# Dilated attention: queries and keys of half of the tokens in one 512-column projection step

### What does this kernel compute?

```python
def rmsnorm(x, g):
    xf = x.astype(f32)
    y = xf * lax.rsqrt(jnp.mean(xf * xf, axis=-1, keepdims=True) + NORM_EPS)
    return (y * g.astype(f32)).astype(x.dtype)

def dilated_window_attention(x, pos, w_in, q_gain, k_gain, w_out):
    B, S, _ = x.shape                      # 1, 256
    q, k, v = jnp.split(x @ w_in, 3, axis=-1)   # w_in: 1024 x 9216
    shp = (B, S, A_GROUPS * A_HEADS, A_HEAD_DIM)
    q = rope(rmsnorm(q.reshape(shp), q_gain), pos)
    k = rope(rmsnorm(k.reshape(shp), k_gain), pos)
    v = v.reshape(shp)
...
        o, lse = _dilated_band(q[:, :, sl], k[:, :, sl], v[:, :, sl], window, dilation)
...
    return o.reshape(B, S, A_HEADS * A_HEAD_DIM) @ w_out
```

### What was edited?

Queries and keys of a group are loaded as one pair of chunks: each chunk holds four of the eight blocks of 128 inputs, and 512 columns (256 of queries beside 256 of keys, in two DMAs). The step that computed queries of all 256 tokens now computes queries and keys of the first 128 tokens, and the step that computed keys does the second 128; both steps read both chunks, and the first chunk is released half-way through the second step, the second chunk at its end. The value step between groups stays as it was. The bank's two halves are now queries and keys in place of two halves of the tokens, so norms, rotation tables and the copy after the turn take their tables and destinations by that. The order of all instructions on ScalarE, VectorE and GpSimd, the splitting of chunks among them, is as before.

```diff
@@ load_weights
+        if tag == "pair":
+            at = nn // 2
+            self.sp.e.dma_start(dst[:, :, 0:at], src[0].rearrange("(k p) n -> p k n", p=128)).then_inc(*self.raws[c % NRAW].up((c, "left")))
+            self.sp.e.dma_start(dst[:, :, at:nn], src[1].rearrange("(k p) n -> p k n", p=128)).then_inc(*self.raws[c % NRAW].up(c))
+            return
@@ dilated_pe
+        pair = []
+
+        def queries_keys(hs, g):
+            cols = [slice(c + g * 1024 + hs * 256, c + g * 1024 + hs * 256 + 256) for c in (0, 3072)]
+            return [self.pe_chunk([w_in[k0 * 128:k0 * 128 + 512, n] for n in cols], 4, 512, "pair") for k0 in (0, 4)]
+
+        def part(tb, j, b, done):
+            c, wh, wl = pair[j]
+            xs = slice(tb * 128, tb * 128 + 128)
+            for k in range(4):
+                kt = 4 * j + k
+                pe.wait_ge(self.lo, c)
+                pe.wait_ge(self.xl, ("dil", kt))
+                if kt == 0:
+                    self.pe_bank(b)
+                m = self.mm3(PS[:, b, :], (self.XH[1][:, kt, xs], self.XL[1][:, kt, xs]), (wh[:, k, :], wl[:, k, :]), kt == 0, kt == KT - 1)
+            if tb:
+                m.then_inc(*self.lin.up(c))
+            elif j:
+                m.then_inc(*self.firsts.up(done))
+
         def proj(hs, i):
             g, kind = divmod(i, 3)
-            c0 = kind * 3072 + g * 1024 + hs * 256
             b = i % 2
-            self.pe_tokens(w_in[:, c0:c0 + 256], "dil", 1, b, 256, ("dil", hs, i))
-            self.empties([b], (self.evac, ("dil", "v", hs, g)) if kind == 2 else (self.emptied, ("dil", kind, hs, g)))
+            if kind == 2:
+                c0 = 6144 + g * 1024 + hs * 256
+                self.pe_tokens(w_in[:, c0:c0 + 256], "dil", 1, b, 256, ("dil", hs, i))
+                self.empties([b], (self.evac, ("dil", "v", hs, g)))
+                return
+            if kind == 0:
+                pair[:] = queries_keys(hs, g)
+            for j in range(2):
+                part(kind, j, b, ("dil", hs, i))
+            if kind:
+                self.lin.name(("dil", hs, i))
+            self.empties([b], (self.emptied, ("dil", kind, hs, g)))
...
@@ dilated_act
-            act.wait_ge(self.lin, ("dil", hs, i))
+            act.wait_ge(self.lin if kind else self.firsts, ("dil", hs, i))
...
-            act.e.activation(self.aQK[hs % 2][kind][:, g, :], PS[:, b, :], ACT.Copy).then_inc(*self.evac.up(("dil", kind, hs, g)))
+            dst = self.aQKT[hs % 2][:, :, g, :].rearrange("p w (x t) -> p w x t", x=2)[:, :, :, 128 * kind:128 * kind + 128]
+            act.e.activation(dst, PS[:, b, :].rearrange("p (w x t) -> p w x t", w=2, x=2), ACT.Copy).then_inc(*self.evac.up(("dil", kind, hs, g)))
@@ dilated_dve, dilated_pool
-            C, Sn = self.tA[kind]
+            C = self.tAB[:, :, 0, 64 * kind:64 * kind + 64]
...
-                pool.e.tensor_tensor(two(rs), two(rs), tr(4), ALU.mult).then_inc(*self.norm.up(("dil", hs, i)))
+                pool.e.tensor_tensor(rs, rs, tr(4 + kind), ALU.mult).then_inc(*self.norm.up(("dil", hs, i)))
```

More of the change, by code:

```diff
@@ L145 @@
     "lo", "r_dve", "col", "xl", "mean", "diag", "rstd", "gated", "prod", "res", "maxed", "rotated", "emptied", "o_done", "v_step", "y_dve", "mod",
-    "ones", "sq", "powd", "mul", "hl", "p_step", "norm",
+    "firsts", "ones", "sq", "powd", "mul", "hl", "p_step", "norm",
 ]
@@ L167, in __init__ @@
         self.v_step, self.y_dve, self.mod = s["v_step"], s["y_dve"], s["mod"]
+        self.firsts = s["firsts"]
         self.ones, self.sq, self.powd, self.mul, self.hl = s["ones"], s["sq"], s["powd"], s["mul"], s["hl"]
@@ L266, in phase_views @@
         self.aV = [v(H, 1536 * i, [128, 1536]).rearrange("p (g c) -> p g c", g=3) for i in range(2)]
-        self.aQK = [[v(H, 3072 + 1536 * (2 * i + w), [128, 1536]).rearrange("p (g c) -> p g c", g=3) for w in range(2)] for i in range(2)]
+        self.aQKT = [v(H, 3072 + 3072 * i, [128, 3072]).rearrange("p (w g c) -> p w g c", w=2, g=3) for i in range(2)]
+        self.aQK = [[t[:, w] for w in range(2)] for t in self.aQKT]
         self.aSM = [v(H, 9216 + 768 * i, [128, 768]) for i in range(2)]
@@ L325, in phase_views @@
         self.tA = [[TAB[:, 256 * w + 128 * x:256 * w + 128 * x + 128].rearrange("p (b d) -> p b d", b=2) for x in range(2)] for w in range(2)]
+        self.tAB = TAB[:, 0:512].rearrange("p (w x c) -> p w x c", w=2, x=2)
         self.tB = [[TAB[:, 512 + 192 * w:512 + 192 * w + 192].rearrange("p (b d) -> p b d", b=2),
@@ L1248, in turn @@
             self.pe_bank(b)
[L1249 to L1252, removed]
+            for o in range(0, 512, 128):
+                m = self.tr(PS[:, b, o:o + 128], QR[kind][:, o:o + 128])
             m.then_inc(*self.turned.up(("dil", kind, hs, g)))
@@ L1545, in dilated_pool @@
         f = lambda t: t.rearrange("p (b h d) -> p b h d", b=2, h=4)
-        two = lambda t: t.rearrange("p (b h) -> p b h", b=2)
-        tr = lambda a: self.TR[:, a:a + 2].unsqueeze(2).to_broadcast([128, 2, 4])
+        tr = lambda a: self.TR[:, a:a + 1].to_broadcast([128, 8])
         emptied = None
@@ L1557, in dilated_pool @@
                 pool.wait_ge(self.powd, ("dil", "square"))
-                pool.e.tensor_tensor(two(ss), two(ss), tr(6), ALU.mult).then_inc(*self.p_step.up(key("ss")))
+                pool.e.tensor_tensor(ss, ss, tr(6 + kind), ALU.mult).then_inc(*self.p_step.up(key("ss")))
                 pool.wait_ge(self.p_step, key("ss"))
@@ L1566, in dilated_pool @@
                 pool.wait_ge(self.p_step, key("pow"))
-                pool.e.tensor_tensor(two(rs), two(rs), tr(4), ALU.mult).then_inc(*self.norm.up(("dil", hs, i)))
-                C, Sn = self.tA[kind]
+                pool.e.tensor_tensor(rs, rs, tr(4 + kind), ALU.mult).then_inc(*self.norm.up(("dil", hs, i)))
+                Sn = self.tAB[:, :, 1, 64 * kind:64 * kind + 64]
                 x, q = f(XR[kind]), f(QR[kind])
```

### Where does the old version spend its time?

How to read it: one execution, slowest core, us unless ns; L and a number is a source line. 1 busy time by engine, 2 the same in 40 slices (tenths; PEclk the granted TensorE clock), 3 DMA queues, 4 the chain that set the end, 5 groups by cost and what they waited for, 6 DMA issues and landing times.

```text
span 2322.8 us, 38495 instructions
## 1 busy us (share of the span) xinstructions
PE 2262.3 (97%) x17039; PEld 2064.6 (89%) x17039; DVE 1206.5 (52%) x1456; ACT 982.4 (42%) x1182; POOL 521.0 (22%) x445
## 2 busy tenths in 40 slices
PE   9999899999999999999999999999999999999999
PEld 9999899988999999767999977798888888778999
DVE  5645565656555655466655446462132265565444
ACT  4433354444443444355444356443313234554442
POOL 3112544331220221221222121002202210241221
PEclk9999999999999999999999999999999999999999
DMA  8555443355556555698555311123233232214552
GB/s 278 175 175 163 141 139 127 123 173 186 181 176 192 176 182 181 222 325 313 176 185 175 128 46 37 37 91 109 91 102 98 91 122 91 73 55 154 184 186 77
DMA packets 205248, 344.77 MB, mean 148 GB/s; under 512 B 8845, under 2 KB 69498, under 8 KB 205082
## 3 DMA queue, kind: packets, MB, share of 16 engines
q1 hardware_dynamic: 205082, 342.31, 44.9%
HBM read 341.24 MB, written 1.05 MB: 147 GB/s over the span
## 4 chain that ended last, share of the span: by engine, by line
PE 81%; DVE 6%; POOL 6%; ACT 3%; issue 1%; DMA 1%; SPq 0%; DVEq 0%; POOLq 0%; ACTq 0%
PE PS L472 79%; PE PS L488 3%; POOL small L1565 1%; DVE WL L458 1%; ACT WH L442 1%; POOL small L1563 1%; POOL TMP L1574 1%; POOL small L1558 1%; DVE TMP L1487 1%; DVE small L1465 1%; DVE XL L647 1%; DMA raw<-in_b_w_out 0%; POOL TMP L1575 0%; DVE TMP L1492 0%; POOL TMP L2861 0%
## 5 line engine op out<-in xcount | busy, mean ns | idle before, releaser
L458 DVE TENSOR_TENSOR WL<-raw,WH 128x2048 fp32r<-128x2048 f32 (+2 forms) x281 | 656.6, 2347 | 660.4 <-ACT WH L442 660.4
L472 PE MATMUL PS<-XH,WH 128*128 128x256 f32 (+1 forms) x2368 | 696.6, 294 | 6.3 <-DVE WL L458 3.3
L472 PE MATMUL PS<-XH,WL 128*128 128x256 f32 (+1 forms) x2368 | 693.9, 293 | 0.0
L472 PE MATMUL PS<-XL,WH 128*128 128x256 f32 (+1 forms) x2368 | 693.9, 293 | 0.0
L442 ACT ACTIVATE WH<-raw 128x2048 fp32r<-128x2048 f32 (+2 forms) x281 | 519.5, 1859 | 336.8 <-PE PS L472 330.5
L472 PEld LDWEIGHTS PS<-XH,WH 128*128 128x128 f32 x2368 | 453.4, 191 | 18.3 <-issue 4.1
L472 PEld LDWEIGHTS PS<-XL,WH 128*128 128x128 f32 x2368 | 453.6, 192 | 8.9
L472 PEld LDWEIGHTS PS<-XH,WL 128*128 128x128 f32 x2368 | 453.5, 192 | 8.8
L472 PE MATMUL PS<-WH,XH 128*128 128x256 f32 (+2 forms) x944 | 282.9, 300 | 13.8 <-DVE TMP L1487 8.5
L472 PE MATMUL PS<-WL,XH 128*128 128x256 f32 (+2 forms) x944 | 275.6, 292 | 0.0
L472 PE MATMUL PS<-WH,XL 128*128 128x256 f32 (+2 forms) x944 | 275.5, 292 | 0.0
(11 more groups left out here) (258 smaller groups left out, 2581.6 us busy)
## 6 DMA issues: line engine op xcount, KB each, us to landing
raw<-in_ffn_w_in SPq DMA_DIRECT2D x88, 1024.0 KB, 5.2
raw<-in_w_mod SPq DMA_DIRECT2D x48, 1024.0 KB, 7.0
raw<-in_ffn_w_out SPq DMA_DIRECT2D x40, 1024.0 KB, 5.0
raw<-in_a_w_in SPq DMA_DIRECT2D x36, 1024.0 KB, 5.0
raw<-in_w_mlp_in SPq DMA_DIRECT2D x32, 1024.0 KB, 5.6
raw<-in_w_mlp_out SPq DMA_DIRECT2D x32, 1024.0 KB, 5.0
raw<-in_gla_w_in SPq DMA_DIRECT2D x12, 1024.0 KB, 5.7
raw<-in_attn_w_qkv SPq DMA_DIRECT2D x6, 1024.0 KB, 5.1
```

The costliest lines, as they stand in the source:

```text
L458: dve.e.tensor_tensor(self.WL[j % NRAW][:, 0:nk * nn], self.raw[j % NRAW][:, 0:nk * nn], wh.bitcast(F32), ALU.subtract).then_inc(*self.lo. ...
L472: return self.pe.e.matmul(out, l, r, start=start, stop=stop, skip_group_check=skip)
```

### How long did it take before?

| | |
|---|---|
| time, median of 3 | 2322.83 us |
| the profiled execution's own time / its span | 2324.07 us / 2322.8 us |
| TensorE busy | 2262.3 us (97%) |
| VectorE, ScalarE, GpSimd busy | 1206.5, 982.4, 521.0 us |
| TensorE's granted clock, mean | 0.994 |
| the 21 query and key norms in the stretch from 215 to 470 us: GpSimd's power, line 1565 | 1.64 us each |
| TensorE's waits from 386 to 462 us (a steady set): on VectorE line 1487, ScalarE lines 1421 and 1394 | 0.7, 0.4 and 0.4 us in total |

### Faster or slower?

Run time stayed within half a per cent, up by 0.47%.

The changed kernel takes 2333.33 us (median of 4 runs, 2331.52 to 2336.47) against 2322.73 us (2322.5 to 2322.99): a ratio of 1.0047, with a 95% interval of 1.0033 to 1.006. It is slower. The profiled execution has its own time of 2331.52 us and a span of 2330.2 us.

What follows compares the result with a forecast made beforehand. It took TensorE's projections and the serial query and key norms to bound the dilated stage by turns. Losses of 5 us around the first set and 5 us in steady sets, less about 2 of slack, gave 2331 us (2320 to 2338).

Steps and rivals of the forecast that it cites:

- Wide products start 0.227 us apart, so a query or key step takes 5.45 us for 6.0: Query and key steps on TensorE: 24 wide matmuls each, 0.3 to 0.5 us less, 7 to 12 us over 24 steps.
- a part of the gain hides behind the norm chain: Dilated stage: the serial norm chains hide part of the 7 to 12 us of TensorE time saved.
- In the third group of a steady set TensorE stands 3 us: Third group's query step, steady sets: second chunk wanted at 407.9, ready at 411.0, so 3 us of standing.
- The loss of a set, near 1.8 us in the prediction: Each of three steady sets: the standing less 1.2 us of shorter steps loses near 1.8 us, 5 us in all.
- The second group of a steady set, and its first, lose little: Steady sets: splits done at 458.8 (second group) and 434.8 (first) cost these groups' query steps little.
- The first set loses about 5 us: 1.6 in each of two groups, and as much at the next set's first step: First set and next set's first step: TensorE waits for the second chunk's split, about 5 us, all on the chain.
- About 2 us go into slack: Whole sum: slack takes up part of the 10 us loss, about 2 us.
- the strongest case for the other side: Stalls fall into waits already there, half of the shorter steps stays, near 2317 us; faster by over 0.2% had 0.14.

### Why was the prediction right in direction and size, and where its sum was not?

The prediction said 2331 us (2320 to 2338), slower by over 0.2%; 2333.33 us was measured, ratio 1.0047. The main cause of the outcome is the one it named: a query step now needs the low part of the pair's second chunk half-way, and VectorE makes that part in its old place, behind the rotation of the keys before, so TensorE stands for it. With that need taken away and all else left, the kernel took 2318.73 us, a ratio of 0.9978 to the kernel before on the same chip, and the dilated stage ended 17.1 us sooner than in the changed kernel. With the need alone put into the kernel before, it took 2341.65 us, a ratio of 1.0072.

Point by point (a set is nine projection steps, queries, keys and values of three groups; the first set runs alone, and the three steady sets are interleaved with the attention of the set before):

- *Wide products start 0.227 us apart, so a query or key step takes 5.45 us for 6.0.* The pace held (0.23 us in the changed kernel), but the gain of a step was put too high: the 6.00 us were read off a step that began after a wait of 2.26 us. The first step of the first steady set begins behind other work in both kernels, and its part of the chain of waits went from 5.76 to 5.49 us (the kernel before, then the changed one):

```profile
285.59 5.76 PE PS L472 x48
...
285.63 5.49 PE PS L480 x24
```

  That a part of the gain hides behind the norm chain held too: without the wait a steady set took 73.5 us for 74.24, so its six wide steps gave 0.74 us where the prediction put 1.2 on the chain.
- *In the third group of a steady set TensorE stands 3 us.* It stood 2.85 us, three times. (Before, the chunk was needed at the start of the next step, half a step later than now.) The loss of a set, near 1.8 us in the prediction, was 2.3 us where the clock held (76.56 for 74.24) and 4.0 where it fell (78.22). Against the set without the wait, a set with it and with full clock takes 3.06 us more.
- *The second group of a steady set, and its first, lose little.* They stood 0.38 us and not at all.
- *The first set loses about 5 us: 1.6 in each of two groups, and as much at the next set's first step.* This step failed. The two groups lost 1.94 and 1.96 us against the kernel before, somewhat more than forecast, but the next set's first step showed no pause: the last turn of the first set stands ahead of it and waits for the same rotation as the split, so the split was done by 287.1 us, before the second half was reached at about 288.2. And the stage's first step, which the prediction left out, gained 3.85 us. The first set ended even, 284.98 us for 284.93.
- *About 2 us go into slack.* No run shows slack of that size: the steady pause of 2.85 us lengthened its set by all of that. For the same reason the stalls did not fall into waits that were there anyway, as the strongest case for the other side had it.
- *The granted clock was not in the sum.* It fell to 0.50 for about 3 us after two of the three steady pauses. With ten spare products in these pauses the clock held, the pauses' ends stayed where they were, and the stage ended 3.2 us sooner (2329.58 us, ratio 1.0034).

So the sum was near by luck, through errors that cancel: the first set was put at a loss of 5 us and ended even, and the steady sets were put at 5 us and lost 10.3. Taken apart by the traces, the 10.3 us that the stage lost are 9.2 us of three steady pauses (3.06 each), 4.5 us of the wait in the first set and 3.2 us of slow clock behind two steady pauses, less 6.8 us that the wide steps gain, of which 3.9 us come at the stage's start: 9.2 + 4.5 + 3.2 - 6.8 = 10.1. In the first set the clock fell as well, but ahead of the moment that the split sets, and cost nothing: the second half of the query step began 4.91 us after its first there, and 4.92 us after it at full clock, when the wait alone was put into the kernel before.

That the start's gain comes from wide products feeding longer on each block as it arrives was read off the two traces (TensorE busy for 4.78 of 5 us there against 3.15, the clock at 1.00 afterwards against a mean of 0.57) and not tried by itself. The clock fell there in both kernels with narrow query and key steps that were traced, and in none of the five with wide ones.

On the slow clock, the Trainium skill ("TensorE: Matmul & The Clock Gate", "HAM oscillation — how this bites in real kernels") describes a kernel whose waits for the next slice let the clock fall again and again. The trace agrees in part: after the pauses of 2.85 us the clock fell to 0.50 twice and held once.

### What carries over to other kernels?

When two steps are merged to share their weights, ask of every input when it is first needed now, and where the engine that makes it does so in its own program order: here one chunk was needed half a step earlier than before, and its split stayed where it was. A gain of 6.8 us on the busiest engine was outweighed by a piece of 2.2 us on another that no longer ended in time. An order of VectorE's program with that piece further ahead was not tried. Filling such a pause with spare work brings back only what the clock took, and spare work that overruns the pause costs more than it saves.

### What did the runs show of the hardware?

The clock does not follow from the length of a pause alone. TensorE stood 2.25 to 2.27 us ahead of the second group's query step of the first set in the kernel before, in the changed kernel and in four of the five edits. The clock fell to 0.50 of full speed within 0.7 us of that step's start in the changed kernel, in the one without the need after the first set and in the one with ten spare products. It stayed at 1.00 in the first half of that step in the kernel before, in that kernel with the wait alone, and in the changed kernel with no need of the second chunk, whose instructions up to there are those of the changed one. What decides was not settled.

The changed kernel's four times spread over 5 us, those of the kernel before over 0.5 us on the same chip. But where most of the experiments ran, the kernel before spread over 6.1 us in 17 executions and the kernel without the wait over 7.7 us in 8, so the spread cannot be put down to the pauses. The Trainium skill ("TensorE: Matmul & The Clock Gate", "What's actually happening") calls the count of slow matmuls at a kernel's start run-variable. The mean granted clock of those 17 executions varied too, from 0.993 to 0.997; whether the same thing made the changed kernel's clock hold after one steady pause and fall after two, no run shows.

At the lower level the wide products started 0.43 us apart, and at full clock 0.23. The Trainium skill ("TensorE: Matmul & The Clock Gate", "Wait — 56ns, not 53.3ns?") gives 426.7 ns and 215.7 ns for 512 columns: the first agrees, and for the second the measured pace decides. Each product here has a weight load of its own; whether that is the difference was not tried.
